# Scale vector by matrix products, reordered vector-engine steps, and unread products ahead of TensorE's waits

## What was changed

It does five things. Ahead of chosen waits it puts products of `ones` and `ident` into a PSUM bank whose content nobody reads: by the numbers in the diff 9 + 41 + 65 + 10 + 3 + 16 = 144 in each half. In the first ingest phase the scale vector is made by matrix-vector products on TensorE, put between the transposes, and is turned into columns; the shift vector stays with the vector engine, and the loads of the two alternate. In the residual steps the vector engine adds the last square and updates x before it makes the low part of y. In the last residual phase of a half the first transposition of x comes one step later. In the pooling phase the loads and sums of the modulation begin two steps later, and fall in other places.

```diff
@@ -131,6 +131,11 @@
         return [(self.y_split[k % 2], (self.y_base + KT * c + k) // 2 + 1) for k in range(KT)]
+
+    def keep_warm(self, pe, bank, n):
+
+        for _ in range(n):
+            self.nc.tensor.matmul(bank[:, CH - P:CH], self.ones[:, :], self.ident[:, :], start=True, stop=True)
 
@@ -529,6 +534,7 @@
 NHF = 4
+SCALE_BANKS, SCALE_FROM = (2, 6), 4
 ROWS = CH // P
@@ -578,8 +584,15 @@
         if half == 0 and ingest:
-            places = [core.before_h[:, i, :] for i in range(2 * KT)]
-            ada = Modulation(core, ctx, A, [(0, SHIFT), (0, SCALE)], tag, core.bank[3], D, 0, 2, places)
+            places = [core.before_h[:, i, :] for i in range(KT)]
+            ada = Modulation(core, ctx, A, [(0, SHIFT)], tag, core.bank[3], D, 0, 1, places)
+            scale_w = [core.before_h[:, KT + k, :] for k in range(KT)]
+            scale_row = core.sb(f"{tag}_scale_row", [1, D], F32, ctx)
+            s_sw = [core.sem(f"{tag}_scale_w_loaded{k}") for k in range(KT)]
+            s_sm = core.sem(f"{tag}_scale_multiplied")
+            s_sr = core.sem(f"{tag}_scale_row_copied")
+            s_sc = core.sem(f"{tag}_scale_turned")
+            s_sd = core.sem(f"{tag}_scale_ready")
         elif half == 0 and layer == 0 and depth > 2:
@@ -597,7 +610,9 @@
             if ada:
-                ada.load(sp, 0, ada.pieces)
+                for k in range(KT):
+                    sp.dma_start(scale_w[k], A["ada_w"][0, k * P:k * P + P, SCALE * D:SCALE * D + D]).then_inc(s_sw[k], 16)
+                    ada.load(sp, k, k + 1)
                 w.load_to(sp, tile0 + 2)
@@ -665,6 +680,21 @@
 
+            def multiply_scale(k):
+                pe.wait_ge(s_sw[k], 16)
+                for i, b in enumerate(SCALE_BANKS):
+                    ins = nc.tensor.matmul(core.bank[b][0:1, :], core.cond[:, k:k + 1], scale_w[k][:, i * CH:i * CH + CH],
+                                           start=(k == 0), stop=(k == KT - 1))
+                if k == KT - 1:
+                    ins.then_inc(s_sm, 1)
+
+            def turn_scale():
+                pe.wait_ge(s_sr, len(SCALE_BANKS))
+                for m in range(KT):
+                    ins = nc.tensor.matmul(core.bank[3][:, KT + m:KT + m + 1], scale_row[0:1, m * P:m * P + P],
+                                           core.ones[0:1, 0:1], start=True, stop=True)
+                ins.then_inc(s_sc, 1)
+
             for j, (c, d) in enumerate(steps):
@@ -675,6 +705,8 @@
                     ins.then_inc(s_xt, 1)
+                    if ada and SCALE_FROM <= j < SCALE_FROM + KT:
+                        multiply_scale(j - SCALE_FROM)
                 elif j == 0:
@@ -682,22 +714,25 @@
                     sum_squares(c - 1)
-                if final and j > TURN_LAG - 1:
+                if final and j == 2:
+                    turn_x(0)
+                if final and j >= 2:
                     turn_x(j - TURN_LAG)
...
                     turn_x(j)
+            if ada:
+                for t in range(len(ada.blocks)):
+                    ada.reduce(pe, t)
+                turn_scale()
             if final or ada:
...
                 late.reduce(pe, 5)
-            if ada:
-                for t in range(len(ada.blocks)):
-                    ada.reduce(pe, t)
             pe.wait_ge(s_x, len(steps) - 1)
@@ -773,15 +808,17 @@
             for j, (c, d) in enumerate(steps):
-                if not ingest and c + 1 < NCH and d % 2 == 0:
-                    core.lower_y(dve, nc.vector, c + 1, [d])
+                if j > 1 or ingest and j:
+                    add_square(j - 1)
                 if not ingest:
...
                                                    here, op0=ALU.mult, op1=ALU.add).then_inc(s_x, 1)
-                if j:
-                    add_square(j - 1)
+                if not ingest and j == 1:
+                    add_square(0)
+                if not ingest and c + 1 < NCH and d % 2 == 0:
+                    core.lower_y(dve, nc.vector, c + 1, [d])
                 if j == len(steps) - 1:
@@ -797,7 +834,13 @@
             if ada:
-                ada.accumulate(dve, KT, ada.pieces)
+                dve.wait_ge(s_sc, 1)
+                here = slice(0, KT)
+                nc.vector.tensor_tensor(core.modS[:, here], core.bank[3][:, KT:2 * KT], core.modS[:, here], ALU.add)\
+                    .then_inc(s_sd, 1)
+                dve.wait_ge(s_sd, 1)
+                nc.vector.tensor_tensor(core.modA[:, here], core.modS[:, here], core.modA[:, here], ALU.mult).then_inc(s_sd, 1)
+                dve.wait_ge(s_sd, 2)
                 ada.finish(dve)
@@ -884,6 +927,9 @@
             if ada:
+                act.wait_ge(s_sm, 1)
+                for i, b in enumerate(SCALE_BANKS):
+                    nc.scalar.activation(scale_row[0:1, i * CH:i * CH + CH], core.bank[b][0:1, :], ACT.Copy).then_inc(s_sr, 1)
                 w.round_to(act, tile0 + 2)
@@ -1004,6 +1050,8 @@
                     pe.wait_ge(s_gw[n % 2], 16 * (n // 2) + 16)
+                if i == 0:
+                    core.keep_warm(pe, bank[7], 9)
                 pe.wait_ge(s_conv, i + 1)
@@ -1548,9 +1596,10 @@
             def gram(u):
-                pe.wait_ge(s_silu[1], u + 1)
                 if u:
                     pe.wait_ge(s_at, u)
+                core.keep_warm(pe, bank[3], WARM_GRAM.get(u, 0))
+                pe.wait_ge(s_silu[1], u + 1)
                 for b in range(BU):
@@ -1560,6 +1609,9 @@
 
+                if u == 1:
+                    pe.wait_ge(s_at, UNITS)
+                core.keep_warm(pe, bank[3] if u else bank[6], WARM_LEVEL.get(u, 0))
                 if u:
@@ -1622,6 +1674,7 @@
                         .then_inc(s_gp, 1)
+                    core.keep_warm(pe, bank[7], 10)
                     pe.wait_ge(s_gd, GD_COPIED)
@@ -1641,6 +1694,7 @@
             level_first(UNITS)
+            core.keep_warm(pe, bank[3], 3)
             level_second(UNITS)
@@ -2022,6 +2076,8 @@
 GD_STEP, GD_COPIED, GD_ROWS = 10, 13, 14
+WARM_GRAM = {11: 8, 13: 18, 15: 15}
+WARM_LEVEL = {0: 36, 1: 9, 5: 9, 8: 7, 16: 4}
 AB_BANKS = (6, 3)
@@ -2185,7 +2241,9 @@
                     update_state()
+            core.keep_warm(pe, bank[1], 7)
             turn_out(NB - 1)
+            core.keep_warm(pe, bank[1], 9)
             core.leave(pe, "pe")
@@ -2331,7 +2389,7 @@
             ada = Modulation(core, ctx, A, jobs, tag, bank[5], CH, 3, 3)
-            per = -(-ada.pieces // (4 * (NG - 1)))
+            per = -(-ada.pieces // (4 * (NG - 1) - GT))
         s_rc = core.sem(f"{tag}_recip_loaded")
@@ -2353,7 +2411,7 @@
             core.enter(sp)
-            w.load_to(sp, tile0 + 3)
+            w.load_to(sp, tile0 + 4)
             core.fence(sp)
@@ -2361,8 +2419,8 @@
                 for i in range(4 * g, 4 * g + 4):
-                    if ada:
-                        ada.load(sp, max(0, per * i - 3), per * i + 3)
+                    if ada and i >= GT:
+                        ada.load(sp, max(0, per * (i - GT - 1) + 3), per * (i - GT) + 3)
                     w.load_to(sp, tile0 + i // 2 * 2 + 4 + i % 2)
@@ -2403,7 +2461,7 @@
                 for m in range(len(ada.blocks) if ada else 0):
-                    if i == 2 * ((KT * m + KT - 1) // per) + 5:
+                    if i == 2 * ((KT * m + KT - 1) // per + GT) + 5:
                         ada.reduce(pe, m)
@@ -2472,8 +2530,8 @@
                             V.tensor_copy(u[t][:, 0:HALO], tail).then_inc(s_head, 1)
-                    if ada and g < NG - 1:
-                        ada.accumulate(dve, per * (4 * g + c), per * (4 * g + c + 1))
+                    if ada and 0 < g < NG - 1:
+                        ada.accumulate(dve, per * (4 * g + c - GT), per * (4 * g + c - GT + 1))
                 if ada and g == NG - 1:
@@ -2497,7 +2555,7 @@
                     if ada and g < NG - 1:
-                        ada.accumulate(dve, per * (4 * g + 2 + c), per * (4 * g + 3 + c))
+                        ada.accumulate(dve, per * (4 * g + c), per * (4 * g + 1 + c))
             core.leave(dve, "dve")
```

## The computation

```python
cond = jax.nn.silu(c)
for layer in range(DEPTH):                 # 4: RG-LRU, gated DeltaNet, pooling, windowed attention
    mod = cond @ ada_w[layer] + ada_b[layer]
    shift, scale, gate = jnp.split(mod[:, None, :], 3, axis=-1)
    h = rms_norm(x, norm_w[layer]) * (1.0 + scale) + shift
    y = mixer[layer](h)                    # h @ w_in, the mixer's own work, then @ w_out
    x = x + gate * y
return rms_norm(x, final_norm_w)
```

## Where the time went without the edit

| what | value |
|---|---|
| time, median of 3 runs | 3575.91 us (3573.37 to 3576.22) |
| the profiled execution | 3569.85 us, span 3568.1 us |
| mean granted TensorE clock | 0.967 |
| TensorE (PE) busy | 3316.8 us, 93% |
| vector engine (DVE) busy | 2307.7 us, 65% |
| scalar engine (ACT) / GpSimd (POOL) busy | 1514.9 us / 952.0 us |
| share of the chain that ended last | PE 70%, DVE 16%, ACT 4%, DMA 4%, issue 4% |
| granted clock, 40 to 65 us | 0.50 |
| granted clock, 350 to 365 us | 0.50 |
| granted clock, 650 to 655 us | 0.50 |
| granted clock, 695 to 705 us | 0.50 |

### Profiler output for the unedited kernel

How to read it: one execution, slowest core, us unless ns; L and a number is a source line. 1 busy time by engine, 2 the same in 40 slices (tenths; PEclk the granted TensorE clock), 3 DMA queues, 4 the chain that set the end, 5 groups by cost and what they waited for, 6 DMA issues and landing times.

```text
span 3568.1 us, 49267 instructions
## 1 busy us (share of the span) xinstructions
PE 3316.8 (93%) x18911; PEld 2680.0 (75%) x18911; DVE 2307.7 (65%) x3812; ACT 1514.9 (42%) x2635; POOL 952.0 (27%) x495
## 2 busy tenths in 40 slices
PE   5998999799999999999889999988999999999998
PEld 3776688677887777888767777876778777788876
DVE  6887888763467765565457767896536564565553
ACT  4665365333344124323466655653334431342234
POOL 1003233211143124222510042432121421422243
PEclk7999899899999999999989999998999999999999
DMA  4434455444743523111231123554449211221112
GB/s 170 132 111 136 120 145 148 124 108 130 263 172 94 162 89 89 49 31 37 71 124 55 46 78 87 153 137 112 126 111 351 81 54 53 65 72 37 36 48 95
DMA packets 569015, 383.83 MB, mean 108 GB/s; under 512 B 67802, under 2 KB 522445, under 8 KB 568781
## 3 DMA queue, kind: packets, MB, share of 16 engines
q1 hardware_dynamic: 568781, 380.68, 35.7%
HBM read 299.01 MB, written 80.54 MB: 106 GB/s over the span
## 4 chain that ended last, share of the span: by engine, by line
PE 70%; DVE 16%; issue 4%; ACT 4%; DMA 4%; SPq 1%; POOL 1%; ACTq 0%; DVEq 0%; POOLq 0%
PE bank L231 52%; DVE dnp_conv L1866 3%; PE bank L250 2%; DVE dnp_diag_term L1944 2%; DVE h_lo L724 1%; PE bank L2394 1%; DVE dnp_diag_inv L1947 1%; PE bank L2603 1%; DMA dn_planes<-dnp_inv_t 1%; PE bank L2644 1%; PE bank L2630 1%; DVE res_h L712 1%; PE bank L1556 1%; DVE res_ada_sums L297 1%; POOL w_lo L213 1%
## 5 line engine op out<-in xcount | busy, mean ns | idle before, releaser
L231 PE MATMUL bank<-h_hi,w_hi 128*128 128x512 f32 x3488 | 1424.6, 408 | 39.3 <-DVE x_res L781 8.9
L231 PE MATMUL bank<-h_hi,w_lo 128*128 128x512 f32 x3488 | 1374.1, 394 | 0.0
L231 PE MATMUL bank<-h_lo,w_hi 128*128 128x512 f32 x3488 | 1373.4, 394 | 0.0
L213 POOL TENSOR_TENSOR w_lo<-w_raw,w_hi 128x1024 fp32r<-128x1024 f32 x262 | 651.4, 2487 | 1438.2 <-ACT w_hi L204 1437.6
L231 PEld LDWEIGHTS bank<-h_hi,w_hi 128*128 128x128 f32 x3488 | 664.5, 191 | 206.6 <-issue 27.9
L231 PEld LDWEIGHTS bank<-h_lo,w_hi 128*128 128x128 f32 x3488 | 665.5, 191 | 142.6 <-issue 12.8
L231 PEld LDWEIGHTS bank<-h_hi,w_lo 128*128 128x128 f32 x3488 | 663.3, 190 | 144.9
L204 ACT ACTIVATE w_hi<-w_raw 128x1024 fp32r<-128x1024 f32 x292 | 307.9, 1054 | 267.1 <-PE bank L231 128.8
L1866 DVE SCALAR_TENSOR_TENSOR dnp_conv<-dnp_raw,dn_conv_w,dnp_conv 128x512 f32<-128x512 f32 x288 | 265.6, 922 | 237.8 <-ACT dnp_conv L1688 230.4
L127 POOL TENSOR_TENSOR h_lo<-y,h_hi 128x512 fp32r<-128x512 f32 x72 | 102.2, 1432 | 501.9 <-ACT h_hi L118 501.3
L127 DVE TENSOR_TENSOR h_lo<-y,h_hi 128x512 fp32r<-128x512 f32 x56 | 100.5, 1814 | 153.8 <-ACT h_hi L118 153.7
(11 more groups left out here) (327 smaller groups left out, 4684.2 us busy)
## 6 DMA issues: line engine op xcount, KB each, us to landing
dnr_in<-dn_planes SPq DMA_DIRECT2D x112, 512.0 KB, 7.1
dn_planes<-y SPq DMA_DIRECT2D x192, 256.0 KB, 2.5
w_raw<-in_dn_w_in SPq DMA_DIRECT2D x64, 512.0 KB, 4.5
w_raw<-in_swa_w_in SPq DMA_DIRECT2D x36, 512.0 KB, 3.7
w_raw<-in_rg_w_in SPq DMA_DIRECT2D x32, 512.0 KB, 4.9
w_raw<-in_rg_w_out SPq DMA_DIRECT2D x32, 512.0 KB, 3.8
w_raw<-in_dn_w_out SPq DMA_DIRECT2D x32, 512.0 KB, 3.9
w_raw<-in_pool_w_in SPq DMA_DIRECT2D x32, 512.0 KB, 4.1
```

The costliest lines, as they stand in the source:

```text
L213: alu.tensor_tensor(self.lo[j % SLOTS][:, :, :], self.raw[j % 2][:, :, :], self.hi[j % SLOTS][:, :, :].bitcast(F32), ALU.subtract).then_in ...
L231: ins = self.nc.tensor.matmul(out, w[slot][:, k, :], x[:, k, cols], start=(k == 0 and n == 0), stop=(k == KT - 1 and n == 2))
```

## A guess before measuring

TensorE was taken to bound most of the kernel, short of operands where the change acts. Credits of 6 + 10 + 4 + 2 = 22 us off 3575.9 us gave 3554 us, range 3534 to 3570 us.

## Measured

The edit saved 1.7% of the run time.

The changed kernel takes 3515.89 us (median of 4 runs, 3506.46 to 3518.98) against 3574.89 us before (4 runs, 3573.37 to 3576.22), a ratio of 0.9831 with a 95% interval of 0.9811 to 0.985.

A forecast was written before the change was run, and what follows sets the result against it.

The forecast's parts named there:

- The side: Whole kernel: faster by over 0.2%, chance 0.84; within 0.2%, 0.10; slower by over 0.2%, 0.06.
- The orders: Residual steps: updating x before the low part of y shortens TensorE's 8.9 us of waiting for x; credited 4 us.
- The unread products: About nine waits in each half: products nobody reads fill them; credited 5 us a half, 10 us in all.
- The mechanism: Behind the stored inverse: 24 large products took 8.13 us against 5.50 us later, 2.6 us lost at granted clock 0.50.
- The feared overrun: Unread products outlast their waits: 288 take at least 43 us; 3619 us if all stand outside, about 3590 us if half.
- Ingest: First ingest phase: scale work of about 10.4 us and half the partition sums leave the vector engine; credited 6 us.
- the 3.58 us of partition sums: First ingest phase: partition sums beginning at 59.34 us, half of which was to leave the chain.
- The later sums of the pooling phase: Pooling phase: starting the modulation's sums later was credited with 2 us.

## Looking back

### Why the prediction was wrong

The side was right and the size was not: 59 us measured against 22 us forecast, outside the range of 3534 to 3570 us. The main cause of the gain is the vector engine's new order in the residual steps, x updated ahead of the low part of y and with the last square out of its way. The kernel before with the new order and the later first turn alone took 3529.31 us against 3566.80 us on the same chip, 37.5 us less; a kernel with all of the change but the later first turn gained 50.8 us there (3515.97 us). Of the 50.9 us between the traces, 39.0 us lie in the residual phases, which are 38.2 us shorter with the two orders alone.

**The orders were credited with 4 us and give about 39 us of the 50.9 us.** This is the step that failed. It was priced by the wait of the large products for the vector engine's update of x, 8.9 us in two places. But TensorE reads the updated x a second time, in the final residual phase, where it turns it for the output, and that wait stands in another row, for ScalarE's weighted x: 21.0 us in 10 waits before, 6.5 us in 4 after. The longest stood at the first turn, 5.4 us, with the low part of y in front of the update of x and a product at a granted clock of 0.72 behind it; the stretch around it gave 12.8 us in the two halves. In later steps the turn could start 6.82 us after a product's end, and TensorE had 5.93 us of other work: two products took 13.00 us, after the change 11.86 us, 6.7 us over six steps. With the seam of the two column blocks, the two final phases went from 270.4 to 244.2 us. The residual phases behind layers 0, 1 and 2 gave 12.8 us more, three times the whole credit; with the two orders alone they gave 11.3 us. There TensorE waits for the vector engine's sum of squares at the seam, a row that had also been left out of the sum: 25.3 us before, of which 12.6 us in the first ingest, and 5.7 us after. With the square alone put back behind x it was 12.7 us again, and the phases behind layers 1 and 2 took 10.0 us more.

**The forecast did not mention that the first turn of x comes later.** With it put back to its old place, and all else as changed, the kernel took 3515.97 us and the final phases 1.6 us more, so little was missed there. It would have mattered with the old order of the vector engine, where the final phases took 270.4 us without it and 257.0 us with it, 13.4 us. The two remedies work on the same wait and their worths don't add.

**The unread products were credited with 10 us; they give about 4 us.** Without them the kernel took 3520.30 us, 4.3 us above a run on the same chip that had them and lacked only the later first turn. The mechanism was right: behind the stored inverse the 24 products that had taken 8.13 us at first took 6.95 us, and at the next such place 5.67 us against 7.25 us. The feared overrun did not come, though the 288 products kept TensorE busy for 70.7 us and not the 43 us worked out from transpositions. Where they stand they came near the credit: the DeltaNet phase and the residual phase behind it took 10.4 us more without them (1401.9 us against 1391.5 us), of the 15.5 us that the two had gained. As the forecast had it, what they won up to 690 us was waited for again on the vector engine's chain, 4.5 us of lead at 616 us and 0.5 us at 694 us, and what they won behind it was kept. What the forecast did not have is that other phases were 6.9 us shorter without them, 3.8 us of it in pooling, so that the kernel kept 3.5 us by the traces. Whether the products cause that or it is the spread of two executions is open.

**Ingest was credited with 6 us; the first large product starts 3.7 us earlier**, at 62.4 us instead of 66.1 us, and at 61.3 to 63.3 us in the five other runs with the new ingest. The forecast took 10.4 us of the vector engine's sums off the chain. They ended at 52.19 us instead of 59.34 us, 7.15 us earlier, since the sums of the shift vector, whose partition sums had begun at 49.0 us, now ended 3.2 us later. And the 3.58 us of partition sums were not halved:

```profile
50.86 1.29 DVE res_ada_sums L302
...
52.19 3.57 PE bank L310 x16
55.77 3.51 PE bank L694 x16
```

The trace has two rows for each float32 product (576 for the 288 unread ones), so the 16 rows were the eight products of one vector all along, the other vector's having been done while the vector engine still worked. The eight turns of the scale row then add 3.51 us behind them, at a granted clock of 0.66 from 40 to 65 us; the forecast had named them without a price of their own.

**The later sums of the pooling phase were credited with 2 us and give nothing**: 427.1 us before, 427.3 us after. In the first half 12.3 us gained among its first eight products were lost again later, 13.6 us, most of it at two places in its middle. At the first of these the chain now runs through the moved sums and the loads they wait for, from 1187 to 1197 us. No run had this part of the change alone.

### What to carry to other kernels

When an engine updates a value, list every reader of it on the bottleneck engine and every engine in between, and count from the end of the producing product to the consumer: here 6.82 us of chain against 5.93 us of other work cost 1.1 us for every two products, in a loop in which the vector engine had time to spare. Look at the first step apart: there TensorE had no other work yet, and the same order cost a wait of 5.4 us. Work that nobody waits for in that step belongs behind the update, and the worth of such a move is a threshold, so two half-measures may each return most of it and their worths don't add. A higher granted clock is worth only what the chain keeps of it: 93 us fewer at half clock gave about 4 us.

### What the runs showed of the hardware that was not expected

The low part of y takes the vector engine 2.46 us here, and the update of x, with as many elements, 0.74 us. The vector engine before, from 1737 us:

```profile
1752.04 2.46 DVE L127 TENSOR_TENSOR h_lo<-y,h_hi 128x512 fp32r<-128x512 f32 x1 [6.49 <-ACT h_hi L118]
1754.43 0.74 DVE L781 SCALAR_TENSOR_TENSOR x_res<-bank,mod_gate,x_res 128x512 f32<-128x512 f32 x1
1755.09 0.68 DVE L751 TENSOR_TENSOR res_sq_total<-res_sq_total,res_sq 128x512 f32<-128x512 f32 x1
```

and GpSimd at the same time:

```profile
1751.56 2.39 POOL L213 TENSOR_TENSOR w_lo<-w_raw,w_hi 128x1024 fp32r<-128x1024 f32 x1 [2.29 <-ACT w_hi L204]
```

GpSimd's subtraction begins 0.48 us earlier and ends at 1753.95 us, and the vector engine's ends 0.55 us later. After the change the square, which takes 0.68 us when GpSimd rests, meets the same subtraction:

```profile
1725.81 1.96 DVE L786 TENSOR_TENSOR res_sq_total<-res_sq_total,res_sq 128x512 f32<-128x512 f32 x1 [0.85 <-ACT res_sq L911]
```

```profile
1724.81 2.41 POOL L218 TENSOR_TENSOR w_lo<-w_raw,w_hi 128x1024 fp32r<-128x1024 f32 x1 [3.99 <-ACT w_hi L209]
```

It also ends 0.55 us after GpSimd's end, at 1727.77 us. The Trainium skill, SBUF — State Buffer, section Who interferes with whom, says that a vector instruction with two SBUF inputs contends with a GpSimd instruction that reads SBUF, over a port pair that is an exclusive lock, and that the order of issue decides which of the two is blocked. Both places agree with it. So does the rest of the trace of before. In six places where GpSimd rests the low part takes 0.69 us, and in 26 that begin under its subtraction 2.3 to 2.5 us. The update of x, which reads one of its two inputs from PSUM, takes 0.74 to 0.75 us in 15 places under the subtraction, as it does elsewhere. So most of the 2.35 us for which the low part stood in front of x was time held by GpSimd. The hold did not go away with the new order: the addition of a square went from a mean of 875 to 1080 ns, and the vector engine's busy time from 2307.7 to 2368.0 us. The kernel got faster because the held instruction no longer stands between a product and the x that TensorE waits for.
